# A fold with a tile of its own for its odd half, the last fold's transposition one unit later, and another order of VectorE's maxima and low parts where the attention fills

## The chip, the cores and the metric

The program runs on all 8 cores of one Trainium2 chip, four on each of its two dies. Every core computes the whole first block of the model and then its own 128 tokens of the second block; no core waits for another. The time of an execution is the device time of the slowest core, in microseconds (us). The engines of a core have short names below: PE is TensorE's matmuls, PEld its weight loads, DVE is VectorE, ACT is ScalarE, POOL is GpSimd, SP the queue that issues most transfers.

## The reference, cut to what matters

Two blocks of a transformer in float32, batch 1, 1024 tokens of width 1024. The change touches two stages of the first block, its Fourier branch and its attention.

```python
u = rmsnorm(h, norm_g)                      # h: 16 meta tokens and 1024 tokens, 1040 positions
proj = u @ w_in                             # f_in, f_gate (512 each), q (512), k, v (128 each), a_gate (512)

# Fourier branch: a transform over the 1040 positions and over 64 channels, real part
fr = real(fftn(f_in, axes=(position, channel), norm="ortho"))
f_out = (fr @ w_fmix + b_fmix) * silu(f_gate)

# attention: 8 query heads of 64 on 2 key heads, over all 1040 positions
s = (rope(rmsnorm(q)) @ rope(rmsnorm(k)).T) * 64 ** -0.5
a_out = (softmax(s) @ v) * silu(a_gate)
h = h + concat(f_out, a_out) @ w_out        # then a final rmsnorm
# second block: stick-breaking attention, a convolution, a gated feed-forward layer
```

## The kernel before

The program is written engine by engine, with semaphores set by hand. Each engine works through a list in a fixed order, so an instruction that waits holds up everything behind it in that list. A float32 product is made of three fast ones: each operand is split in a high part (the rounded value, mostly made by ScalarE, at times by GpSimd) and a low part (what is left, mostly made by VectorE), and `three` (lines 755 to 758) multiplies high by high, high by low and low by high. So nearly every result of TensorE passes through ScalarE for its high part and through VectorE for its low part before TensorE can use it again.

**The fold.** The transform over positions uses symmetry. `fold(f)`, f from 0 to 3, runs on VectorE for one tile of 128 channels: it adds position n to position 1040 - n into the tile FEVEN (line 2054) and takes their difference in place, over the first half of `u`, which is a view of the tile FRAW (line 2055); then it folds each of the two halves once more into FSUM (lines 2057, 2058). `turn_folded(f)` on TensorE transposes FSUM (lines 863, 866), `folded_hi(f)` on ScalarE and `folded_lo(f)` on VectorE (lines 2067, 2071) make the high and low parts. After the third of them TensorE starts the transform proper: for each of two halves h, eight units in the order DFT_ORDER, seven matmuls each, the last of which is line 925; ScalarE (line 1543) and VectorE (line 2137) split each unit's result. The constant LAST_FOLD_AT says ahead of which unit of the first half the fourth transposition stands in TensorE's list, and also ahead of which unit's split `folded_hi(3)` and `folded_lo(3)` stand in the lists of ScalarE and VectorE. The fourth transposition waits until the low parts of the third tile are done. Units 6 and 7 (the last column tile) are the first that need the low parts of the fourth. Ahead of its split of unit 2, VectorE waits until the fourth transposition has read FSUM, since the results take its place. GpSimd splits the next weight chunk at the same time (lines 624 to 627); line 627 reads two operands from SBUF.

**The attention.** The work goes in 16 blocks of one head and 512 queries. For a block, `score_rows(i)` (line 1024, three matmuls of 348 columns, four times a block) computes scores with queries in rows; `minimum(i)` on VectorE (line 2246) takes the extremum of each row (q is held with its sign turned, so the code calls the maxima minima). The four results of a block go through a transfer into a row of the tile q_hi_and_min. Then `score_columns(b, j)`, j from 0 to 4 (lines 1043, 1044), computes scores again, less the extremum, with keys in rows; ScalarE takes the exponential twice, once in full (`probs_full`, line 1680) and once rounded (`probs_hi`, line 1696), VectorE makes the low part (`probs_lo`, line 2259, both operands in SBUF), and `attend(b, j)` (lines 1063 to 1065) multiplies by the values. Of the fourth key pair, j = 3, GpSimd makes both parts (`last_probs`, lines 660, 662). `score_rows(i)` waits for `minimum(i - 1)`, since both use the same banks of PSUM; VectorE's `minimum(i)` waits for `score_rows(i)`.

**The fill of the attention.** Extrema run two blocks ahead (AHEAD), so 12 of them are taken before the loop over blocks. They lie between the last products of the attention's gate: `fm_unit` for the gate's last chunk is cut in two halves of 24 matmuls each (lines 756 to 758), and `gate_half_step` puts score rows 4, 5, 7 and 8 and two sets of score columns between its matmuls. After the second half TensorE goes on with score rows 9, score columns (0, 4), score rows 10, `attend(0, 0)`, score rows 11 and then the loop over blocks, which begins with `score_columns(1, 0)` and `attend(0, 1)`. Both gate halves share bank 3 of PSUM with the attention's sums: `a_gate_half(0)` and `a_gate_half(1)` on VectorE (line 2234) free it, each after three steps on ScalarE (lines 1640 to 1642); `attend(0, 0)` waits for the second of them. VectorE's list for the fill, written by hand, is what the change reorders.

Of the kernel before, what the change touches and what calls it, by code (L numbers as in the profile page):

```python
# [16 lines left out]
ALU = mybir.AluOpType  # L17
# [4 lines left out]
P = 128  # L22
# [5 lines left out]
POS = N_TOK + META  # L28
# [6 lines left out]
FOLD = POS // 2  # L35
# [64 lines left out]
FIN = [(0, 0), (1, 0), (2, 0), (0, 1), (1, 1), (2, 1), (3, 0), (3, 1)] + [(f, c) for f in range(4) for c in (2, 3)]  # L100
FIN_MM = [sum(c < 3 for _, c in FIN[:n + 1]) for n in range(len(FIN))]
DFT_ORDER = [(0, 0), (0, 1), (1, 0), (1, 1), (0, 2), (1, 2), (0, 3), (1, 3)]
LAST_FOLD_AT = 3
FIN_TILES = {2: (2, 3), 4: (4,), 5: (5,), 6: (6,), 7: (7,)}


# [122 lines left out]
def two_block_kernel(nc, a, weights, const, own, scratch, out):  # L229
    ctx = ExitStack()  # L230
    with ctx:
# [4 lines left out]
        def at(name, shape, first, dt=F32):  # L236
            size = int(np.prod(shape[1:]))
            assert first + size <= TOP, (name, first + size, TOP)
            return nc.alloc_sbuf_tensor_at(name, shape, dt, offset=base + 4 * first)
# [22 lines left out]
        R2 = A0 + 17408  # L262
# [19 lines left out]
        GAINS = at("qk_gains", [P, 2, DH], R2 + 12448)  # L282
        FSUM = at("fold_sum", [P, 2, 2, FOLDS], R2 + 11296)
        FEVEN = at("fold_even", [P, FOLD + 1], R2 + 19456)
        TAIL = at("dft_tail", [P, 4, HALF], R2 + 13384, F32R)
        FRAW = at("f_in_t", [P, 4, POS], R2 + 14424)
        VROW = at("vector_rows", [VROWS, 3, P], R2 + 18584)
# [1687 lines left out]
        def _(v):  # L1975
# [10 lines left out]
            def link(ins):  # L1986
                v.wait_ge(S["v_chain"], mark(ins))
# [59 lines left out]
            def fold(f):  # L2047
                if f >= 2:
                    v.wait_ge(S["ft_mm"], 3 * (f - 1))
                v.wait_ge(S["fi_free"], 10 + 2 * f)  # L2050
                u, both = FRAW[:, f, :], FSUM[:, f % 2, :, :]
                m = QUARTER + 1
                mark(v.tensor_copy(FEVEN[:, 0:FOLD + 1:FOLD], u[:, 0:FOLD + 1:FOLD]))
                link(v.tensor_tensor(FEVEN[:, 1:FOLD], u[:, 1:FOLD], u[:, POS - 1:FOLD:-1], ALU.add))
                link(v.tensor_tensor(u[:, 1:FOLD], u[:, 1:FOLD], u[:, POS - 1:FOLD:-1], ALU.subtract))
                for kind, (y, ops) in enumerate(((FEVEN, (ALU.subtract, ALU.add)), (u, (ALU.add, ALU.subtract)))):
                    mark(v.tensor_tensor(both[:, kind, 0:m], y[:, 0:m], y[:, QUARTER:FOLD + 1][:, ::-1], ops[0]))
                    v.tensor_tensor(both[:, kind, m:2 * m], y[:, 0:m][:, ::-1], y[:, QUARTER:FOLD + 1],
                                    ops[1]).then_inc(S["fold_sum"], 1)
                v.wait_ge(S["fold_sum"], 2 * f + 2)  # L2060
# [51 lines left out]
            for q in range(2):  # L2112
# [4 lines left out]
                mark(v.tensor_tensor(ROPE[:, 2 * q + 1, :, :].rearrange("p t (f e) -> p t f e", e=2),  # L2117
                                     ROPER[:, 1, :, :].rearrange("p t (f e) -> p t f e", e=2), swapped, ALU.mult))
            v.wait_ge(S["v_chain"], chain[0])
            fold(0)  # L2120
            fold(1)
            folded_lo(0)
            fold(2)
# [4 lines left out]
            for h in range(2):  # L2128
                for m in range(8):
                    n = T_DFT + 16 * h + m  # L2130
                    kind, ct = DFT_ORDER[m]
# [109 lines left out]
            def minimum(i):  # L2241
                b = i // 4
                v.wait_ge(S["sc_mm"], i + 1)
                if b >= AHEAD + 1 and i % 4 == 0:
                    v.wait_ge(S[f"qb_in{(b - AHEAD - 1) % 2}"], 80 * ((b - AHEAD - 1) // 2 + 1))
                v.tensor_reduce(NM[:, b % (AHEAD + 1), i % 4:i % 4 + 1], PB[:, 0:3, 0:KPART], mybir.AxisListType.XY,  # L2246
                                ALU.min).then_inc(S["sc_max"], 1)
# [30 lines left out]
            minimum(4)  # L2278
            minimum(5)
            a_gate_half(0)  # L2280
            minimum(6)
            probs_lo(0, 0)
            minimum(7)
            probs_lo(0, 1)
            minimum(8)
            probs_lo(0, 2)
            minimum(9)
            minimum(10)
            a_gate_half(1)
            minimum(11)  # L2290
            for b in range(1, BLOCKS):
                later = b + AHEAD < BLOCKS
# [380 lines left out]
```

## Time and profile before

| | |
|---|---|
| median of 3 timed runs | 949.6 us (948.85 to 949.62) |
| profiled execution, its own time | 924.8 us |
| its span, slowest core (core 5) | 923.0 us, so 1.8 us lie around it |
| spans of the other cores | 917.8 to 922.9 us |
| mean granted TensorE clock | 0.991 to 0.993 of full speed on all cores |
| busy: PE, DVE, ACT, POOL | 97%, 62%, 45%, 27% of the span |

The profile records one execution; times in it are microseconds from the start of the span, so a row that begins with 280.04 starts 280.04 us into it. The timed runs take 24.8 us more than the profiled execution; which stage they spend it in no row shows. A difference between two kernels is worked out in the profiled execution and carried over to the median as it is.

### The profile page before, as it was taken

To read this page: it belongs to the slowest core of one execution; us is meant where nothing else is said; L and a number is where in the kernel's file an instruction comes from. 1 tells how busy PE (TensorE), PEld (TensorE's weight loads), DVE (VectorE), ACT (ScalarE), POOL (GpSimd) and SP (SyncE) were. 2 spreads that over 40 slices of the span, in tenths; PEclk is the share of its full clock that TensorE was granted. 3 is DMA by queue.
4 is the path that set the end of the run, shared out by engine and by line. 5 is a ranking of instruction groups with operands and counts; after the bars stand their busy time and mean duration, and the time that the engine had idled before them with its cause. 6 is when DMAs were issued, how large, how long until landed. Compare 5 with 4: busy or idle time off the path is not lost.

```text
span 923.0 us, 13465 instructions; the slowest of 8 cores (917.8 to 923.0 us)
## 1 busy us (share of the span) xinstructions
PE 891.4 (97%) x5280; PEld 755.4 (82%) x5280; DVE 574.5 (62%) x882; ACT 412.0 (45%) x714; POOL 246.8 (27%) x214
## 2 busy tenths in 40 slices
PE   6998999999997999999999999999999999999996
PEld 5998997888875777777778877888888978999995
DVE  5678583377644999999971048721777542276666
ACT  6424351122233777777770035431444422364444
POOL 3223633305423344444430605232200000000001
PEclk9999999999997999999999999999999999999999
DMA  7221302301231110311103334623322775999950
GB/s 240 79 75 47 92 25 91 111 5 50 87 103 58 29 23 19 100 38 24 24 0 114 115 115 153 196 64 119 92 90 67 222 261 173 333 343 342 342 179 23
DMA packets 38821, 107.56 MB, mean 117 GB/s; under 512 B 13847, under 2 KB 14259, under 8 KB 34919
## 3 DMA queue, kind: packets, MB, share of 16 engines
q1 hardware_dynamic: 31543, 86.04, 29.9%
q10 hardware_dynamic: 7040, 20.13, 6.4%
q8 instruction: 42, 0.69, 0.3%
q0 software_dynamic: 176, 0.54, 0.2%
q14 instruction: 20, 0.16, 0.1%
HBM read 95.65 MB, written 8.91 MB: 113 GB/s over the span
## 4 chain that ended last, share of the span: by engine, by line
PE 85%; DVE 6%; ACT 3%; issue 3%; POOL 2%; DMA 1%; ACTq 0%; DVEq 0%; POOLq 0%
PE psum L756 13%; PE psum L757 13%; PE psum L758 13%; PE psum L1349 9%; PE psum L1187 6%; PE psum L1043 3%; PE psum L1044 3%; PE psum L1063 3%; PE psum L1024 3%; PE psum L1065 3%; PE psum L1064 3%; PE psum L1286 2%; PE psum L1335 2%; POOL w_ring L627 1%; PE psum L767 1%
## 5 line engine op out<-in xcount | busy, mean ns | idle before, releaser
L627 POOL TENSOR_TENSOR w_ring<-w_staging,w_ring 128x1024 fp32r<-128x1024 f32 (+1 forms) x38 | 90.6, 2384 | 3.2
L756 PE MATMUL psum<-u,w_ring 128*128 128x260 f32 (+1 forms) x256 | 89.0, 348 | 1.9 <-DVE u L2023 0.9
L2246 DVE TENSOR_REDUCE min_columns<-psum 128x1 fp32r<-128x1044 f32 x64 | 79.6, 1244 | 17.9 <-PE psum L1024 16.9
L757 PE MATMUL psum<-u,w_ring 128*128 128x260 f32 (+1 forms) x256 | 87.2, 341 | 0.0
L758 PE MATMUL psum<-u,w_ring 128*128 128x260 f32 (+1 forms) x256 | 87.1, 340 | 0.0
L624 POOL TENSOR_TENSOR w_ring<-w_staging,zero 128x8 fp32r<-128x8 f32 x38 | 10.2, 268 | 276.1 <-PE psum L758 236.7
L1349 PEld LDWEIGHTS psum<-x_times_gain,own_w 128*128 128x128 f32 x704 | 81.8, 190 | 1.6
L1349 PE MATMUL psum<-x_times_gain,own_w 128*128 128x130 f32 x704 | 82.2, 274 | 0.0
L1680 ACT ACTIVATE probs_t_full<-psum 128x1024 f32<-128x1024 f32 x64 | 63.7, 1023 | 27.9 <-PE psum L1044 20.0
L736 POOL TENSOR_TENSOR ffn_mid<-up_conv 128x128 f32<-128x128 f32 x21 | 9.6, 457 | 234.5 <-ACT up_conv L1924 147.6
L2259 DVE TENSOR_TENSOR probs_t<-probs_t_full,probs_t 128x1024 fp32r<-128x1024 f32 x49 | 60.5, 1258 | 11.9 <-PE psum L758 6.0
L1187 PE MATMUL psum<-h_own_t,own_w 128*128 128x130 f32 (+1 forms) x512 | 60.2, 276 | 0.4 <-ACT merge_gates L1821 0.4
L1187 PEld LDWEIGHTS psum<-h_own_t,own_w 128*128 128x128 f32 x512 | 58.8, 191 | 2.2 <-issue 1.3
L756 PEld LDWEIGHTS psum<-u,w_ring 128*128 128x128 f32 x256 | 48.3, 189 | 8.8 <-DVE u L2023 1.1
L1063 PE MATMUL psum<-probs_t,v_hi_ones_lo 128*128 128x512 f32 x128 | 52.1, 407 | 2.3 <-DVE gate_e L2234 1.9
L660 POOL TENSOR_SCALAR probs_t<-probs_t_full 128x1024 fp32r<-128x1024 f32 x15 | 23.2, 1549 | 113.4 <-ACT probs_t_full L1680 75.1
L758 PEld LDWEIGHTS psum<-u,w_ring 128*128 128x128 f32 x256 | 48.4, 189 | 5.8
L757 PEld LDWEIGHTS psum<-u,w_ring 128*128 128x128 f32 x256 | 48.3, 189 | 5.4 <-issue 0.2
L1696 ACT ACTIVATE probs_t<-psum 128x1024 fp32r<-128x1024 f32 x49 | 49.9, 1020 | 4.5 <-PE psum L1044 3.1
L1043 PE MATMUL psum<-q_stack,k_hi_hi 128*128 128x512 f32 x128 | 51.2, 400 | 0.0
L1044 PE MATMUL psum<-q_hi_and_min,k_lo_and_minus_one 65*128 65x512 f32 x128 | 51.1, 400 | 0.0
L1065 PE MATMUL psum<-probs_t,v_hi_ones_lo 128*128 128x512 f32 x128 | 50.9, 398 | 0.0
(319 smaller groups left out, 2222.1 us busy)
## 6 DMA issues: line engine op xcount, KB each, us to landing
own_w<-weights_up SPq DMA_DIRECT2D x22, 1024.0 KB, 13.7
w_staging<-weights_split SPq DMA_DIRECT2D x33, 512.0 KB, 3.8
own_w<-weights_in SPq DMA_DIRECT2D x32, 512.0 KB, 4.5
own_w<-in_w_down SPq DMA_DIRECT2D x11, 1024.0 KB, 11.2
x_again<-in_x ACTq DMA_DIRECT2D x16, 256.0 KB, 2.8
scratch_x<-h ACTq DMA_DIRECT2D x8, 512.0 KB, 2.8
own_w<-weights_br SPq DMA_DIRECT2D x4, 1024.0 KB, 9.5
own_w<-weights_out SPq DMA_DIRECT2D x4, 1024.0 KB, 10.9
```

What stands on the lines that cost most here:

```text
L627: pool.tensor_tensor(lo[:, 0:width], WS[:, s, 0:width], plain(hi[:, 0:width]), ALU.subtract).then_inc(S["w_split"], 1)
L756: pe.matmul(dst, sh, mh, start=first, stop=False)
L757: pe.matmul(dst, sh, ml, start=False, stop=False)
L758: return pe.matmul(dst, sl, mh, start=False, stop=last)
L1043: pe.matmul(dst, kh, QS[:, 2 * f + r, cols], start=True, stop=False)
L1044: ins = pe.matmul(dst, kb, QB[0:DH + 1, b % 2, :], start=False, stop=True)
L1063: pe.matmul(dst, VV[:, kt, g, 0:P], ph, start=kt == 0, stop=False)
L1065: ins = pe.matmul(dst, VV[:, kt, g, 0:P], pl, start=False, stop=kt == TT - 1)
L1187: ins = pe.matmul(unit_bank(u)[:, 0:OWN - first], OW[own_slot(n)][:, P * k:P * k + P], A2O[:, k, first:OWN], start=k == 0, stop=k == KT - 1)
L1349: return pe.matmul(own_bank(m), OW[own_slot(CHUNK_OF["up", m // 2])][:, first:first + P], XG[:, k, :], start=k == 0, stop=k == KT - 1)
L1680: act.activation(PX[p % 3][:, :], scores_of(b, j), ACT.Exp, scale=-1.0).then_inc(S["sc_exp"], 1)
L2246: v.tensor_reduce(NM[:, b % (AHEAD + 1), i % 4:i % 4 + 1], PB[:, 0:3, 0:KPART], mybir.AxisListType.XY, ALU.min).then_inc(S["sc_max"], 1)
```

## The change

The odd half of a fold goes to a new tile, FODD, of its own; two of its columns, which the subtraction does not write, are set to zero once ahead of the first fold. LAST_FOLD_AT goes from 3 to 4 and moves three things at once: the fourth transposition on TensorE, its high part on ScalarE and its low part on VectorE. In the fill, VectorE takes extrema 6, 7 and 8 ahead of the first low part, and the second half of the gate ahead of the second low part.

```diff
-LAST_FOLD_AT = 3
+LAST_FOLD_AT = 4
...
+        FODD = at("fold_odd", [P, FOLD + 1], R2 + 18584)
...
                 link(v.tensor_tensor(FEVEN[:, 1:FOLD], u[:, 1:FOLD], u[:, POS - 1:FOLD:-1], ALU.add))
-                link(v.tensor_tensor(u[:, 1:FOLD], u[:, 1:FOLD], u[:, POS - 1:FOLD:-1], ALU.subtract))
-                for kind, (y, ops) in enumerate(((FEVEN, (ALU.subtract, ALU.add)), (u, (ALU.add, ALU.subtract)))):
+                link(v.tensor_tensor(FODD[:, 1:FOLD], u[:, 1:FOLD], u[:, POS - 1:FOLD:-1], ALU.subtract))
+                for kind, (y, ops) in enumerate(((FEVEN, (ALU.subtract, ALU.add)), (FODD, (ALU.add, ALU.subtract)))):
...
+            link(v.memset(FODD[:, 0:FOLD + 1:FOLD], 0.0))
             fold(0)
...
             a_gate_half(0)
-            minimum(6)
+            for i in range(6, 9):
+                minimum(i)
             probs_lo(0, 0)
-            minimum(7)
+            minimum(9)
+            a_gate_half(1)
             probs_lo(0, 1)
-            minimum(8)
+            minimum(10)
             probs_lo(0, 2)
-            minimum(9)
-            minimum(10)
-            a_gate_half(1)
             minimum(11)
```

On VectorE, where the attention fills, the kernel before has this from the first half of the gate (gate_e) on; min_columns are the extrema, probs_t the low parts of the probabilities.

```order
L2234 TENSOR_TENSOR gate_e_118<-psum,gate_e_118 128x512
L2246 TENSOR_REDUCE min_columns<-psum 128x1
L2259 TENSOR_TENSOR probs_t<-probs_t_full_104,probs_t 128x1024
L2246 TENSOR_REDUCE min_columns<-psum 128x1
L2259 TENSOR_TENSOR probs_t<-probs_t_full_105,probs_t 128x1024
L2246 TENSOR_REDUCE min_columns<-psum 128x1
L2259 TENSOR_TENSOR probs_t<-probs_t_full_106,probs_t 128x1024
L2246 TENSOR_REDUCE min_columns<-psum 128x1 x2
L2234 TENSOR_TENSOR gate_e_118<-psum,gate_e_118 128x512
L2246 TENSOR_REDUCE min_columns<-psum 128x1
```

The changed kernel has this in the same place (its line numbers are up to two higher).

```order
L2236 TENSOR_TENSOR gate_e_119<-psum,gate_e_119 128x512
L2248 TENSOR_REDUCE min_columns<-psum 128x1 x3
L2261 TENSOR_TENSOR probs_t<-probs_t_full_105,probs_t 128x1024
L2248 TENSOR_REDUCE min_columns<-psum 128x1
L2236 TENSOR_TENSOR gate_e_119<-psum,gate_e_119 128x512
L2261 TENSOR_TENSOR probs_t<-probs_t_full_106,probs_t 128x1024
L2248 TENSOR_REDUCE min_columns<-psum 128x1
L2261 TENSOR_TENSOR probs_t<-probs_t_full_107,probs_t 128x1024
L2248 TENSOR_REDUCE min_columns<-psum 128x1
```

Extrema 7 and 8 have moved ahead of the first low part, and the second half of the gate ahead of the second low part; extremum 10, which stood ahead of the gate's second half, now stands behind it and behind the second low part.

On TensorE, at the start of the transform, the kernel before has the fourth transposition (fold_sum) after the third unit, whose last rows head this piece.

```order
L758 MATMUL psum<-w_ring,f_in 128x260
L925 MATMUL psum<-dft_tail,f_in_rest 128x260
L863 MATMUL psum<-ident,fold_sum 128x128 x8
L866 MATMUL psum<-ident,fold_sum 10x128 x2
L756 MATMUL psum<-w_ring,f_in 128x260
```

The changed kernel, from the same row on:

```order
L759 MATMUL psum<-w_ring,f_in 128x260
L926 MATMUL psum<-dft_tail,f_in_rest 128x260
L757 MATMUL psum<-w_ring,f_in 128x260
L758 MATMUL psum<-w_ring,f_in 128x260
L759 MATMUL psum<-w_ring,f_in 128x260
L757 MATMUL psum<-w_ring,f_in 128x260
L758 MATMUL psum<-w_ring,f_in 128x260
L759 MATMUL psum<-w_ring,f_in 128x260
L926 MATMUL psum<-dft_tail,f_in_rest 128x260
L864 MATMUL psum<-ident,fold_sum 128x128 x8
L867 MATMUL psum<-ident,fold_sum 10x128 x2
L757 MATMUL psum<-w_ring,f_in 128x260
```

One unit of seven matmuls has moved ahead of the transposition. On VectorE the low part of that unit (dft) has moved ahead of the low parts of the fourth tile (f_in); before:

```order
L2137 TENSOR_TENSOR dft<-psum,dft 128x260 x3
L2067 TENSOR_TENSOR f_in<-psum,f_in 128x4x128 x2
L2071 TENSOR_TENSOR f_in_rest<-psum,f_in_rest 10x2x128
L2137 TENSOR_TENSOR dft<-psum,dft 128x260 x5
L2146 TENSOR_TENSOR f_out<-channel_a,psum 128x252
```

and in the changed kernel:

```order
L2139 TENSOR_TENSOR dft<-psum,dft 128x260 x4
L2068 TENSOR_TENSOR f_in<-psum,f_in 128x4x128 x2
L2072 TENSOR_TENSOR f_in_rest<-psum,f_in_rest 10x2x128
L2139 TENSOR_TENSOR dft<-psum,dft 128x260 x4
L2148 TENSOR_TENSOR f_out<-channel_a,psum 128x252
```

The low parts of the fourth tile have one more instruction ahead of them.

## Rows read from the trace of the kernel before

**Rows 1.** The page: span of the slowest core, with those of all.

```profile
span 923.0 us, 13465 instructions; the slowest of 8 cores (917.8 to 923.0 us)
```

**Rows 2.** Stretches: length; busy PE, PEld, DVE, ACT, POOL; granted clock; DMA; GB/s.

```profile
280.00:292.00 12.00, 5.88 (x19) 3.69 (x17) 8.59 (x8) 4.72 (x7) 1.73 (x2) 0.80 0.14 45
292.00:298.00 6.00, 5.65 (x15) 4.41 (x16) 2.08 (x3) 0.20 (x1) 5.24 (x4) 0.55 0.22 87
298.00:488.00 190.00, 189.46 (x855) 147.26 (x854) 171.43 (x134) 144.56 (x180) 83.31 (x44) 1.00 0.15 34
488.00:923.00 435.00, 425.22 (x2809) 368.31 (x2808) 217.81 (x409) 163.17 (x311) 63.35 (x77) 1.00 0.54 177
```

**Rows 3.** TensorE in the fill: start, duration, instruction [idle before it <- ended by].

```profile
268.45 0.64 PE L1024 MATMUL psum<-k_hi_hi,q_stack 128*128 128x348 f32 x3
...
275.61 0.63 PE L1024 MATMUL psum<-k_hi_hi,q_stack 128*128 128x348 f32 x3
276.08 0.40 PE L756 MATMUL psum<-u,w_ring 128*128 128x512 f32 x1
...
280.04 0.39 PE L758 MATMUL psum<-u,w_ring 128*128 128x512 f32 x1
282.97 0.75 PE L1024 MATMUL psum<-k_hi_hi,q_stack 128*128 128x348 f32 x3 [2.54 <-DVE min_columns L2246]
...
285.95 1.07 PE L1024 MATMUL psum<-k_hi_hi,q_stack 128*128 128x348 f32 x3
...
292.35 0.79 PE L1063 MATMUL psum<-probs_t,v_hi_ones_lo 128*128 128x512 f32 x1 [1.93 <-DVE gate_e L2234]
...
295.08 1.07 PE L1024 MATMUL psum<-k_hi_hi,q_stack 128*128 128x348 f32 x3
...
297.55 0.40 PE L1063 MATMUL psum<-probs_t,v_hi_ones_lo 128*128 128x512 f32 x1
```

**Rows 4.** VectorE in the fill, in order of time.

```profile
269.13 1.25 DVE L2246 TENSOR_REDUCE min_columns<-psum 128x1 fp32r<-128x1044 f32 x1 [1.68 <-PE psum L1024]
...
280.54 1.23 DVE L2259 TENSOR_TENSOR probs_t<-probs_t_full,probs_t 128x1024 fp32r<-128x1024 f32 x1 [6.04 <-PE psum L758]
281.68 1.24 DVE L2246 TENSOR_REDUCE min_columns<-psum 128x1 fp32r<-128x1044 f32 x1
...
291.62 0.68 DVE L2234 TENSOR_TENSOR gate_e<-psum,gate_e 128x512 f32<-128x512 f32 x1
```

**Rows 5.** ScalarE in the fill: an exponential, and the gate's last step.

```profile
286.19 1.02 ACT L1680 ACTIVATE probs_t_full<-psum 128x1024 f32<-128x1024 f32 x1 [7.04 <-PE psum L758]
...
288.49 0.63 ACT L1642 ACTIVATE gate_e<-gate_e 128x512 f32<-128x512 f32 x1
```

**Rows 6.** GpSimd's second pass over the fourth key pair, in the fill.

```profile
291.32 2.39 POOL L662 TENSOR_TENSOR probs_t<-probs_t_full,probs_t 128x1024 fp32r<-128x1024 f32 x1
```

**Rows 7.** VectorE from the first fold's subtraction to the fourth tile's low parts.

```profile
60.23 0.70 DVE L2055 TENSOR_TENSOR f_in_t<-f_in_t 128x519 f32<-128x519 f32 x1
...
77.07 1.69 DVE L2055 TENSOR_TENSOR f_in_t<-f_in_t 128x519 f32<-128x519 f32 x1
...
84.62 1.28 DVE L2067 TENSOR_TENSOR f_in<-psum,f_in 128x512 fp32r<-128x512 f32 x2
...
86.37 0.43 DVE L2137 TENSOR_TENSOR dft<-psum,dft 128x260 fp32r<-128x260 f32 x1
```

**Rows 8.** GpSimd beside the fourth fold: the last pass of a weight split.

```profile
76.50 1.70 POOL L627 TENSOR_TENSOR w_ring<-w_staging,w_ring 128x520 fp32r<-128x520 f32 x1
```

**Rows 9.** TensorE at the fourth transposition and after: first rows of units 3, 4, 6.

```profile
82.07 1.74 PE L863 MATMUL psum<-ident,fold_sum 128*128 128x128 f32 x8 [2.97 <-DVE f_in_rest L2071]
...
83.89 0.56 PE L756 MATMUL psum<-w_ring,f_in 128*128 128x260 f32 x1
...
85.55 0.39 PE L756 MATMUL psum<-w_ring,f_in 128*128 128x260 f32 x1
...
87.35 0.28 PE L756 MATMUL psum<-w_ring,f_in 128*128 128x260 f32 x1
```

## The prediction

> **What bounds the kernel now.** I read the spans first [rows 1]: 923.0 us for the slowest core and 917.8 for the fastest, so one core can stand for all. The profiled execution took 924.8 us, so 1.8 lie around the span; the median of the timed runs is 949.6. I subtract the same difference from both.
>
> Then the stretches [rows 2]. From 298 to 488, in the attention's loop, TensorE is busy 189.46 of 190 us, and from 488 to the end 425.22 of 435, at full clock. TensorE is the bound there, so what reaches it earlier at 298 ends earlier by as much, unless something with a clock of its own steps in. The exception is the fill just ahead: in 280 to 292 TensorE is busy 5.88 of 12 us, and from 292 to 298 it is busy but at a granted clock of 0.55, which is nearly all at the lower of its two levels (1.2 instead of 2.4 GHz).
>
> Then TensorE in the fill, in order of time [rows 3]. The reader should look at the brackets. It stops at 280.04 and goes on at 282.97, after 2.54 us in which it waited for an extremum of VectorE; `attend(0, 0)` starts at 292.35, after 1.93 us for the second half of the gate. VectorE's rows [rows 4] say why: at 280.54 it starts a low part after 6.04 us without work, and the extremum for which TensorE waits stands right behind it, at 281.68. Score rows 7, which this extremum takes in, were there from 275.61 on [rows 3]. So the order of VectorE's list makes the wait, not its speed.
>
> The same view at the fourth fold shows the other stall: TensorE sits idle for 2.97 us until 82.07 [rows 9], until the low parts of the third tile are done, while unit 3 of the transform, for which everything is ready, stands behind the transposition.
>
> **The fill, step by step.** I write new times on the old time scale and leave the fold's share out.
>
> Prices. An extremum starts 0.68 after its score rows (268.45 to 269.13) and takes 1.24; after a low part VectorE's next instruction starts 1.14 later (280.54 to 281.68) [rows 3, 4]. Three score rows' matmuls take 0.47 (275.61 to 276.08). Between 276.08 and 280.04 lie 17 matmuls, 0.25 apart on the mean, small waits included [rows 3].
>
> Extremum 7 now follows its score rows at once: 275.61 + 0.68 + 1.24 = 277.53. Score rows 8 wait for nothing and start at 280.04 + 0.25 = 280.29. Extremum 8 runs from 280.97 to 282.21. TensorE meanwhile does the last six matmuls of the gate, 280.76 to 282.26, so score rows 9 follow without a wait. Extremum 9 comes behind the first low part, from 283.3 to 284.5; nothing that ends last hangs on it.
>
> The last matmul of the gate frees ScalarE. Before, from that end (285.95) to the start of the exponential it took 0.24, and from there to the end of the gate's last step 2.93 (286.19 to 288.49 + 0.63) [rows 3, 5]. Now that is 282.26 + 0.24 + 2.93 = 285.43. VectorE is free by then, its gate half takes 0.68 [rows 4] and `attend(0, 0)` starts 0.05 behind it, as before (292.30 to 292.35): 286.16 instead of 292.35, **6.19 earlier**.
>
> What is late next: extremum 10, which now stands behind that gate half and the second low part. It runs from 285.43 + 0.60 + 1.14 = 287.17 to 288.41 (0.60 is the gate's 0.68 less the overlap of about 0.09 that successive rows show). Score rows 11 wait for it. `attend(0, 0)` took 2.73 at the lower clock (292.35 to 295.08) [rows 3] and would end at 288.89, behind the extremum. From score rows 11 to `attend(0, 1)` it took 2.47 (295.08 to 297.55), so the loop is reached at 291.36 instead of 297.55, again 6.19 earlier. That is for the lower clock. At full clock `attend(0, 0)` ends at 287.66, TensorE waits for extremum 10 until 288.46, and score rows and columns take 0.47 + 4 x 0.25: 289.93, or 7.62 earlier.
>
> I take the lower clock, 6.2. The new fill still has gaps (some 0.7 at 282.8, 0.3 at 284.2, 1.1 before 286.16, worked out from the steps above), less than 280 to 292 had with its 6.12 idle, but close together; before, the clock fell around gaps of 2.54 and 1.93.
>
> GpSimd steps in here too. Its second pass began 5.13 behind the exponential (286.19 to 291.32) and took 2.39 [rows 5, 6]; now it would run from 287.6 to 290.0, or 0.8 later where the second low part holds it up. The third low part wants to start at 288.3. Whichever comes second waits (next part). If it is VectorE, extremum 11 ends at 292.4 to 293.1; score rows 12 want it at 292.86 at the lower clock, so it costs 0 to 0.3, but 1.0 to 1.7 at full clock. So the fill is worth 5.9 to 7.6.
>
> **The fold.** The subtraction in a tile of its own: the first fold's took 0.70 in place, with GpSimd at rest; the fourth took 1.69, and ended 0.56 behind a pass of GpSimd (76.50 + 1.70) with two operands in SBUF [rows 7, 8]. The write's place is the same in both. The new tile changes neither what VectorE reads nor GpSimd's pass, so I price it at nothing; the other bound is the whole difference, 0.99, on the path to 82.07. The Trainium skill ("SBUF — State Buffer", section "SBUF: two separate sides") says that a VectorE instruction with two SBUF inputs and a GpSimd instruction that reads SBUF take one pair of ports as an exclusive lock, for the whole instruction. By that rule a new tile saves 0, by the reading that writing in place is slow it saves 0.99; the trace agrees with the rule (0.70 alone, 1.69 beside GpSimd).
>
> The zeroing of two columns stands once ahead of the first fold, 22 us before the stall at 82.07, with ScalarE's copies and TensorE's products between. Its bound is nothing to 0.70, the price of a whole subtraction; I take nothing, since VectorE's later folds wait for TensorE's products and not for each other.
>
> The transposition one unit later: it starts at 82.07 as before, and unit 3 runs in the idle time ahead of it. Unit 4 takes its place at 83.89, unit 5 starts at 85.55 and ends 0.90 later, half of the 1.80 that the two units up to 87.35 took: 86.45 [rows 9]. Unit 6 needs the low parts of the fourth tile. They ended at 86.37, and now have one more low part, 0.43, ahead of them (they began at 84.62) [rows 7]: 86.80, and 86.85 for TensorE. So unit 6 starts at 86.85 instead of 87.35, **0.5 earlier**. Bounds: nothing, if VectorE comes half a microsecond later still; 1.66, unit 3's whole price at the lower clock (83.89 to 85.55).
>
> **Sum.** 6.2 + 0.5 = 6.7: the profiled execution at 918.1, the median at **942.9 us**.
>
> **Rivals.**
>
> *The clock stays up in the fill.* 7.6 + 0.5 = 8.1, or 941.5. For it: less idle time in all. Against it: before, the low stretch went on to 297 although TensorE had been at work since 292.35 [rows 2, 3]. Chance 0.18.
>
> *GpSimd's passes hold VectorE twice in the new fill,* at the third low part and at one more operation with two SBUF operands: 2.39 more on the way to score rows 12, so 4.3 are left, 945.3. For it: the new order puts two low parts where GpSimd splits. Against it: extrema read PSUM and pass freely. Chance 0.13.
>
> *The subtraction in place was itself slow.* All 0.99 arrives at 82.07: 7.7, or 941.9. The row with 0.70 speaks against it. Chance 0.04.
>
> *It does not arrive.* A later stage waits for something that does not move; TensorE idles 9.8 us from 488 on [rows 2], which could take up 6.7. But those transfers are started by TensorE's own progress. 949.6, chance 0.05.
>
> *Slower: VectorE becomes the bound of the attention's loop.* It is busy 171.43 of 190 us from 298 to 488 [rows 2], so 18.6 are spare over some 15 blocks, 1.24 a block. If the fill leaves GpSimd's pass in step with a low part in every block, that is 15 x 2.39 = 35.9, less 18.6, less 6.7: 10.6 slower, 960.2. It decides from (18.6 + 6.7) / 15 = 1.7 a block on. Against it: each block's pass follows an exponential that follows TensorE, so the loop sets its own step, whatever the fill did. Chance 0.04.
>
> **How the numbers follow.** The forecast has 0.56. From 940.2 (the clock up, 7.6, and the fold's 1.66 with it) to 945.6 (just past the twice-held case) lie the forecast, the clock, GpSimd and the slow write, 0.91 together; narrower would drop a case. 0.2% is 1.9 us, about what a measurement of this kernel can tell from no change. Faster by more than that: the same four, 0.91. Within it: 0.05. Slower: 0.04.
>
> **What would show it.** Of the steps: extremum 7 starts within a microsecond of its score rows; no wait of TensorE inside the gate's second half; `attend(0, 0)` starts some 6.2 earlier against the second gate half's first matmul, and the loop's `attend(0, 1)` too; the granted clock is low in a part of the fill; TensorE's idle time ahead of the fourth transposition is 2.1 instead of 2.97; the fourth subtraction still takes about 1.7. Wrong would be: a low part of 2 us or more ahead of extremum 11 that holds score rows 12, idle time of TensorE within the loop, or a shift at 298 that is gone at the end.

## The result, and the profile after

| | before | after |
|---|---|---|
| first comparison, median of 10 executions each | 948.94 us (924.79 to 1011.71) | 942.84 us (942.21 to 1004.56) |
| both kernels on one chip of the experiments, executions with the clock kept | 925.68 us (15 of 23) | 919.78 us (5 of 6) |
| ratio there, 95% interval | | 0.9932 (0.9918 to 0.9946) |
| mean span of the cores that kept the clock there | 921.7 us (e1, 90 cores) | 916.1 us (e4, 46 cores) |

In the executions near 942 us some pairs of cores run for some 160 us near their end at a granted clock of 0.81 and end some 24 us after the others (first rows below); executions of the kernel before at 947 to 948 us, timed for the experiments, have pairs that end as late, at a mean clock of 0.96. The first comparison took its ratio from two executions of the kernel before without such cores, 925 us each, against none of the changed kernel, which made it 1.019 (1.0166 to 1.0215). From here on only cores and executions that kept the clock are compared. There the change is worth 5.7 us of mean span and 6.3 us by the ratio (0.0068 of 925.7). The forecast was 6.7.

The first view sums the late stretches of the changed kernel's profile for two of its cores (length; busy PE, PEld, DVE, ACT, POOL with instructions; granted clock; DMA share; GB/s).

```profile
core 0: us, PE busy (x) PEld busy (x) DVE busy (x) ACT busy (x) POOL busy (x), PEclk, DMA share, GB/s
...
800.00:860.00 60.00, 60.00 (x473) 57.30 (x473) 40.37 (x108) 31.65 (x68) 5.49 (x12) 1.00 0.99 329
...
core 4: us, PE busy (x) PEld busy (x) DVE busy (x) ACT busy (x) POOL busy (x), PEclk, DMA share, GB/s
...
800.00:860.00 60.00, 60.00 (x411) 58.14 (x411) 32.03 (x85) 26.91 (x58) 4.13 (x9) 0.81 0.76 278
```

TensorE is busy all the time on both cores, but core 4 gets through 411 matmuls where core 0 gets through 473. Core 4's span is 940.4 us, core 0's 914.0. So the rows of after that answer to those of before are taken from core 0. First TensorE, from the fourth transposition through the fill to the first matmul of the up projection (start, duration, instruction, idle time before it and what ended it).

```profile
79.86 1.09 PE L864 MATMUL psum<-ident,fold_sum 128*128 128x128 f32 x8 [2.12 <-DVE f_in_rest L2072]
...
83.67 0.39 PE L757 MATMUL psum<-w_ring,f_in 128*128 128x260 f32 x1 [0.81 <-DVE f_in_rest L2072]
...
271.97 0.63 PE L1025 MATMUL psum<-k_hi_hi,q_stack 128*128 128x348 f32 x3
...
280.88 0.74 PE L1025 MATMUL psum<-k_hi_hi,q_stack 128*128 128x348 f32 x3 [0.44 <-DVE min_columns L2248]
...
282.39 0.50 PE L1064 MATMUL psum<-probs_t,v_hi_ones_lo 128*128 128x512 f32 x1 [0.77 <-DVE gate_e L2236]
...
284.67 0.74 PE L1025 MATMUL psum<-k_hi_hi,q_stack 128*128 128x348 f32 x3 [0.61 <-DVE min_columns L2248]
...
286.19 0.40 PE L1064 MATMUL psum<-probs_t,v_hi_ones_lo 128*128 128x512 f32 x1
...
289.16 0.75 PE L1025 MATMUL psum<-k_hi_hi,q_stack 128*128 128x348 f32 x3 [1.40 <-DVE min_columns L2248]
...
293.82 0.64 PE L1025 MATMUL psum<-k_hi_hi,q_stack 128*128 128x348 f32 x3
...
296.79 0.75 PE L1025 MATMUL psum<-k_hi_hi,q_stack 128*128 128x348 f32 x3 [0.45 <-DVE min_columns L2248]
...
793.90 0.83 PE L1350 MATMUL psum<-x_times_gain,own_w 128*128 128x130 f32 x6
```

Score rows 7 start at 271.97 here and at 275.61 before [rows 3], so 3.64 added to a time of this list puts it on the old scale. Most of the 3.64 lies between the two cores and not between the kernels (score rows 7 start from 271.00 to 276.54 on the eight cores before, from 271.55 to 274.44 after), so the table shows what is gained from score rows 7 on:

| TensorE starts | before | after, old scale | shift |
|---|---|---|---|
| `attend(0, 0)` | 292.35 | 286.03 | -6.3 |
| the loop's `attend(0, 1)` | 297.55 | 289.83 | -7.7 |
| score rows 12 | 298.94 | 292.80 | -6.1 |
| score rows 13 | 303.37 | 297.46 | -5.9 |
| score rows 14 | 305.72 | 300.43 | -5.3 |
| score rows 20 | 322.96 | 317.69 | -5.3 |
| the up projection | 802.83 | 797.54 | -5.3 |

So 7.7 us arrive at the loop, 2.4 of them are given back within its first block, and the rest stays: from the up projection to the end of the span it takes 120 us in both (802.83 to 923.0, 793.90 to 914.0). Where they go stands in VectorE's list, with the fourth fold's subtraction in the first row.

```profile
74.85 1.69 DVE L2056 TENSOR_TENSOR fold_odd<-f_in_t 128x519 f32<-128x519 f32 x1
...
272.64 1.25 DVE L2248 TENSOR_REDUCE min_columns<-psum 128x1 fp32r<-128x1044 f32 x1 [1.78 <-PE psum L1025]
...
281.64 0.69 DVE L2236 TENSOR_TENSOR gate_e<-psum,gate_e 128x512 f32<-128x512 f32 x1 [0.82 <-ACT gate_e L1643]
282.25 1.22 DVE L2261 TENSOR_TENSOR probs_t<-probs_t_full,probs_t 128x1024 fp32r<-128x1024 f32 x1
283.38 1.24 DVE L2248 TENSOR_REDUCE min_columns<-psum 128x1 fp32r<-128x1044 f32 x1
284.53 3.41 DVE L2261 TENSOR_TENSOR probs_t<-probs_t_full,probs_t 128x1024 fp32r<-128x1024 f32 x1
287.87 1.23 DVE L2248 TENSOR_REDUCE min_columns<-psum 128x1 fp32r<-128x1044 f32 x1
289.13 2.90 DVE L2255 TENSOR_TENSOR probs_t_meta<-probs_t_meta_full,probs_t_meta 16x512 fp32r<-16x512 f32 x1
```

The same stretch on GpSimd:

```profile
282.68 1.69 POOL L661 TENSOR_SCALAR probs_t<-probs_t_full 128x1024 fp32r<-128x1024 f32 x1 [17.43 <-ACT probs_t_full L1681]
284.45 2.42 POOL L663 TENSOR_TENSOR probs_t<-probs_t_full,probs_t 128x1024 fp32r<-128x1024 f32 x1
...
289.09 2.39 POOL L628 TENSOR_TENSOR w_ring<-w_staging,w_ring 128x1024 fp32r<-128x1024 f32 x1
```

The third low part (284.53) takes 3.41 us where the second takes 1.22, and ends 1.07 behind GpSimd's second pass (284.45 + 2.42). So it seems to have done its own work only when the pass was over, which e5 tests. Extremum 11 (287.87) stands behind it and TensorE waits 1.40 for that. The low part of the columns for the meta tokens (289.13, the columns part below) takes 2.90 beside the weight split at 289.09. Before it took 0.68, with GpSimd at rest (its split had ended at 297.33):

```profile
297.47 0.68 DVE L2253 TENSOR_TENSOR probs_t_meta<-probs_t_meta_full,probs_t_meta 16x512 fp32r<-16x512 f32 x1
```

The sums by stretch (columns as in [rows 2]):

```profile
286.00:292.00 6.00, 4.60 (x21) 3.17 (x19) 5.97 (x3) 3.00 (x4) 5.40 (x4) 1.00 0.00 0
292.00:298.00 6.00, 5.55 (x26) 4.09 (x25) 5.72 (x7) 4.62 (x6) 0.00 (x0) 1.00 0.43 110
298.00:488.00 190.00, 189.47 (x853) 147.40 (x852) 167.29 (x131) 137.04 (x172) 83.67 (x44) 1.00 0.16 40
```

From 286 to 298 VectorE counts as busy 11.69 of 12 us, part of it held, and TensorE is the one that waits. From 298 on it is as in [rows 2]: TensorE without idle time.

### The profile page after: what moved, and what is told of

Its sections match the earlier page's. It is cut to its first block, busy times and chain, and to the rows that moved or that the text cites. A ratio compares the mean times of both kernels' runs of the same rounds, so it can differ in the third digit from the quotient of the medians.

```text
span 940.4 us, 13466 instructions; the slowest of 8 cores (914.0 to 940.4 us)
## 1 busy us (share of the span) xinstructions
PE 914.0 (97%) x5280; PEld 778.4 (83%) x5280; DVE 578.3 (61%) x883; ACT 412.4 (44%) x714; POOL 248.7 (26%) x214
## 4 chain that ended last, share of the span: by engine, by line
PE 84%; DVE 6%; ACT 3%; issue 3%; DMA 1%; POOL 1%; ACTq 0%; DVEq 0%; POOLq 0%
PE psum L757 13%; PE psum L758 13%; PE psum L759 13%; PE psum L1350 10%; PE psum L1188 5%; PE psum L1044 3%; PE psum L1045 3%; PE psum L1064 3%; PE psum L1025 3%; PE psum L1066 3%; PE psum L1065 3%; PE psum L1336 2%; PE psum L1287 2%; PE psum L768 1%; PE psum L981 1%
## 5 line engine op out<-in xcount | busy, mean ns | idle before, releaser
L1350 PEld LDWEIGHTS psum<-x_times_gain,own_w 128*128 128x128 f32 x704 | 97.2, 221 | 1.6
L1350 PE MATMUL psum<-x_times_gain,own_w 128*128 128x130 f32 x704 | 97.5, 306 | 0.0
L2261 DVE TENSOR_TENSOR probs_t<-probs_t_full,probs_t 128x1024 fp32r<-128x1024 f32 x49 | 63.3, 1317 | 3.2 <-ACT probs_t_full L1681 2.6
L1065 PE MATMUL psum<-probs_t,v_hi_ones_lo 128*64 128x512 f32 x128 | 50.9, 397 | 0.0
```

The source lines that it names most:

```text
L1065: pe.matmul(dst[0:DH, :], VV[:, kt, g, P:P + DH], ph, start=False, stop=False)
L1350: return pe.matmul(own_bank(m), OW[own_slot(CHUNK_OF["up", m // 2])][:, first:first + P], XG[:, k, :], start=k == 0, stop=k == KT - 1)
```

## The experiments

All kernels were timed beside the kernel before, on four chips; its executions with the clock kept have medians of 925.68, 925.41, 925.68 and 925.58 us beside e1 to e4, e5 to e8, e9 to e11 and e12, and its cores mean spans of 921.7 to 921.9 us there, so spans can be compared across these chips. The table has what was measured: the median of the executions with the clock kept (how many of all), the ratio to the kernel before, the mean span of the cores that kept the clock (95% of that mean: 0.3 to 0.5 either way).

| | edit | us | ratio (95%) | mean span |
|---|---|---|---|---|
| e1 | kernel before | 925.55 (9 of 12) | 1.0013 (0.9981 to 1.0045) | 921.7 |
| e2 | fill alone | 921.38 (4 of 6) | 0.9949 (0.9933 to 0.9965) | 916.9 |
| e3 | fold alone | 924.84 (11 of 12) | 0.9979 (0.9954 to 1.0004) | 921.2 |
| e4 | both | 919.78 (5 of 6) | 0.9932 (0.9918 to 0.9946) | 916.1 |
| e5 | e4, extremum 11 earlier | 919.06 (5 of 5) | 0.9929 (0.9915 to 0.9943) | 915.2 |
| e6 | e4, extrema 10, 11 earlier | 918.81 (4 of 8) | 0.9924 (0.9908 to 0.9940) | 915.1 |
| e7 | e4, split behind fold | 918.09 (5 of 6) | 0.9919 (0.9904 to 0.9933) | 914.4 |
| e8 | e6 and e7 | 917.39 (3 of 6) | 0.9911 (0.9892 to 0.9930) | 913.6 |
| e9 | e5 and e7 | 917.61 (5 of 5) | 0.9912 (0.9899 to 0.9926) | 913.7 |
| e10 | e9, fold in place | 917.41 (4 of 6) | 0.9909 (0.9894 to 0.9924) | 913.7 |
| e11 | late transposition alone | 925.35 (10 of 12) | 1.0009 (0.9982 to 1.0036) | 921.3 |
| e12 | e9, split later in the loop | 925.34 (11 of 12) | 0.9993 (0.9984 to 1.0002) | 920.6 |

**e1, the kernel before again.** No edit.

> The kernel before, unchanged, to see what its cores do beside the others on one chip. Theory A (the lower granted clock late in the span belongs to the chip and the execution, not to the change): in most executions some pairs of cores come out near a mean granted clock of 0.965, 24 us longer than the rest, so the slowest core takes 946 to 950; the cores that keep the clock take 917 to 923. Theory B (the change brings the lower clock): the slowest core takes 924 to 926 in most executions, and no pair of cores shows 0.965.

Neither theory as it was put: 3 of 12 executions have a pair of cores at a mean clock of 0.96 (938 to 948 us), and so does 1 of 6 of e4 (942.86). So the lower clock comes with the kernel before too, and the changed kernel mostly runs without it on this chip: theory B falls. What decides when it comes is open.

**e2, the fill alone.**

```diff
-            minimum(6)
+            for i in range(6, 9):
+                minimum(i)
             probs_lo(0, 0)
-            minimum(7)
+            minimum(9)
+            a_gate_half(1)
             probs_lo(0, 1)
-            minimum(8)
+            minimum(10)
             probs_lo(0, 2)
-            minimum(9)
-            minimum(10)
-            a_gate_half(1)
             minimum(11)
```

> Only VectorE's new order in the fill; the fold as before. Forecast of the prediction: 6.2 us shorter on cores that keep the clock (median near 915 against some 921 before), bounds 5.9 to 7.6; TensorE's fourth transposition as before. Theory B: all of the lower clock late in the span comes with this part, in every execution at least one pair of cores near 0.965. Rival (the fold's part carries the gain): under 2 us.

4.8 us of mean span and 4.7 by the ratio: less than the 6.2 forecast, and under its lower bound of 5.9. On the mean of the eight cores of the profile, score rows 6 to 13 take 25.3 us instead of 31.1 in e1, and score rows 13 to 60 take 140.3 instead of 139.6. So the fill gains 5.8, and the loop gives 0.7 of it back.

**e3, the fold alone.**

```diff
-LAST_FOLD_AT = 3
+LAST_FOLD_AT = 4
...
-                link(v.tensor_tensor(u[:, 1:FOLD], u[:, 1:FOLD], u[:, POS - 1:FOLD:-1], ALU.subtract))
+                link(v.tensor_tensor(FODD[:, 1:FOLD], u[:, 1:FOLD], u[:, POS - 1:FOLD:-1], ALU.subtract))
...
+            link(v.memset(FODD[:, 0:FOLD + 1:FOLD], 0.0))
```

> Only the fold's parts: the tile of its own, the zeroed columns and the last transposition one unit later; the fill as before. Forecast: 0.5 us shorter on cores that keep the clock (bounds 0 to 1.66), so within the noise of the times, but TensorE's idle time ahead of the fourth transposition is 2.1 instead of 2.97 and the fourth subtraction still takes about 1.7. Rival (writing in place was itself slow): the fourth subtraction takes about 0.7 and the gain is 1.5. Theory B: no pair of cores near 0.965.

0.5 us of mean span, as forecast, but no more than the noise of these means and of the ratio. Idle time ahead of the fourth transposition is 2.12 on four cores and 1.70 to 1.72 on the four where the third fold came off without a hold. VectorE's four subtractions on core 5, all with the tile of their own:

```profile
62.31 1.68 DVE L2056 TENSOR_TENSOR fold_odd<-f_in_t 128x519 f32<-128x519 f32 x1
...
66.32 0.70 DVE L2056 TENSOR_TENSOR fold_odd<-f_in_t 128x519 f32<-128x519 f32 x1
...
72.28 0.70 DVE L2056 TENSOR_TENSOR fold_odd<-f_in_t 128x519 f32<-128x519 f32 x1
...
77.69 1.69 DVE L2056 TENSOR_TENSOR fold_odd<-f_in_t 128x519 f32<-128x519 f32 x1
```

The fourth takes 1.69 on all eight cores, so the rival on writing in place falls here already.

**e4, both again.** The changed kernel as it is.

> The changed kernel again, on the same chip as the other three. Cores that keep the clock: 914 to 918, the sum of the two parts (6.2 + 0.5) below e1. Theory A: the share of executions with pairs of cores near 0.965 is that of e1, and the slowest cores of both differ by 6 to 7 us. Theory B: pairs near 0.965 here in every execution and hardly in e1.

5.7 us of mean span, e2 and e3 together 5.3: the two parts add. Theory A's 6 to 7 is missed by a little.

**e5, extremum 11 ahead of the third low part.** This and the next two are edits to the changed kernel.

```diff
             minimum(10)
-            probs_lo(0, 2)
             minimum(11)
+            probs_lo(0, 2)
```

> The changed kernel, but VectorE takes extremum 11 ahead of the third low part. Theory A (GpSimd's pass of 2.4 us holds the third low part, which took 3.42 us instead of 1.22, and extremum 11 stands behind it): extremum 11 ends 2.5 us earlier, TensorE's wait of 1.42 us ahead of score rows 12 is gone, and 1.0 to 1.6 us of it are left at the end (median 918.2 to 918.9 against 919.8). Rival B (VectorE simply has too much work in the loop's first block, whatever the order): TensorE waits as long one place later, and the time is that of the changed kernel within 0.3 us.

VectorE on core 4:

```profile
287.01 1.25 DVE L2248 TENSOR_REDUCE min_columns<-psum 128x1 fp32r<-128x1044 f32 x1 [0.84 <-PE psum L1025]
288.17 1.32 DVE L2261 TENSOR_TENSOR probs_t<-probs_t_full,probs_t 128x1024 fp32r<-128x1024 f32 x1
289.52 1.57 DVE L2255 TENSOR_TENSOR probs_t_meta<-probs_t_meta_full,probs_t_meta 16x512 fp32r<-16x512 f32 x1
```

and GpSimd there:

```profile
286.00 2.41 POOL L663 TENSOR_TENSOR probs_t<-probs_t_full,probs_t 128x1024 fp32r<-128x1024 f32 x1
```

The extremum runs beside the pass at its usual 1.25, the low part behind it at 1.32 instead of 3.42, and TensorE does not wait ahead of score rows 12. So theory A on the hold is shown. It pays on five cores only: from score rows 6 to 13 they take 23.4 to 23.5 us instead of 25.3, and the other three, whose granted clock in 262 to 300 is 0.96 and not 1.00, take 25.1 to 25.2. With VectorE no longer late, TensorE's clock decides. Of the 1.8 on the five, 1.3 to 1.5 are left at score rows 20 (1.3 on the median of the eight), as the wait ahead of score rows 14 grows from some 0.46 to some 0.7; the mean span falls by 0.9, a little under the range given.

**e6, extrema 10 and 11 ahead of the second and third low part.**

```diff
-            probs_lo(0, 1)
             minimum(10)
-            probs_lo(0, 2)
+            probs_lo(0, 1)
             minimum(11)
+            probs_lo(0, 2)
```

> The changed kernel, but VectorE takes extremum 10 ahead of the second low part and extremum 11 ahead of the third. Theory A: TensorE's waits ahead of score rows 11 (0.62) and 12 (1.42) are both gone, score rows 12 start 2.4 us earlier against score rows 6, and 1.5 to 2.4 us of it are left at the end (median 917.4 to 918.3). Rival B: the same gain as with extremum 11 alone, or none, since the low parts come as much later.

Score rows 12 start 2.5 us earlier on the median core, as theory A has it, but 0.9 is left from score rows 16 on, less than e5's 1.3, and the mean span is that of e5. TensorE on core 0 shows where it went:

```profile
296.08 0.75 PE L1025 MATMUL psum<-k_hi_hi,q_stack 128*128 128x348 f32 x3 [1.38 <-DVE min_columns L2248]
```

That is score rows 14. Rival B is right about this edit: the low parts come later and the wait with them.

**e7, GpSimd's split behind the fourth fold.**

```diff
                 if c == C_FIN:
                     pool.wait_ge(S["v_chain"], REFINE * 3)
+                if c == C_DFT + 3:
+                    pool.wait_ge(S["fold_sum"], 8)
```

> The changed kernel, but GpSimd starts its last weight split of this stage only when the fourth fold is done, so that its pass no longer lies beside the fourth subtraction. Theory A (the pass holds the subtraction): the fourth subtraction takes 0.70 instead of 1.69, TensorE's idle time ahead of the fourth transposition falls from 2.12 to about 1.1, and 0.7 to 1.0 us are left at the end (median 918.8 to 919.1). Rival C (the fourth subtraction is slow for itself, by its tile or what it reads): still 1.69, and no gain; or the later split delays the transform's second half.

VectorE's third and fourth subtraction, core 1:

```profile
70.65 1.70 DVE L2058 TENSOR_TENSOR fold_odd<-f_in_t 128x519 f32<-128x519 f32 x1
...
77.22 0.70 DVE L2058 TENSOR_TENSOR fold_odd<-f_in_t 128x519 f32<-128x519 f32 x1
```

and TensorE's fourth transposition there:

```profile
81.23 1.09 PE L866 MATMUL psum<-ident,fold_sum 128*128 128x128 f32 x8 [0.88 <-DVE f_in_rest L2074]
```

The third still has a pass beside it, the fourth not. 0.70 on all eight cores, the idle time falls by 1.24 (2.12 to 0.88; 0.99 of it is the subtraction, and the copy ahead of it starts what follows 0.26 sooner, taking 0.17 instead of 0.43), and 1.7 us of mean span are gained, more than the 1.0 of the subtraction. Part of the rest goes with the granted clock behind the gap: from 78 to 95 us it is 1.00 on all 32 cores of e7, e8, e9 and e12 (gap of 0.5 to 0.9), on 24 of 48 with the late transposition and the pass beside the fold (after, e3 to e6 and e11, gap of 1.7 to 2.1; from one to all eight in single profiles), and on 3 of 24 with the longest gap (before, e1 and e2, 2.6 to 3.0). From the fourth transposition to score rows 6 it takes 188.7 us in e7, 189.1 on the mean of those 48 cores and 190.2 on that of the 24.

**e8, e6 and e7 together.** The two diffs above.

> Both together: extrema 10 and 11 ahead of the second and third low parts, and GpSimd's split behind the fourth fold. Theory A: the two gains add, 2.2 to 3.4 us under the changed kernel (median 916.4 to 917.6). Rivals B and C: as the changed kernel, 919.8.

2.5 us of mean span under e4, e6 and e7 alone 1.0 and 1.7: they add.

**e9, e5 and e7 together.** The two diffs above.

> The changed kernel with extremum 11 ahead of the third low part and GpSimd's split behind the fourth fold, the two edits that paid most alone (0.9 and 2.1 us of mean span). If they add, as they lie in different stages: mean span near 913.3 against 916.3 for the changed kernel, median 917 or a little under. If the second takes what the first gave: 918.

913.7 us of mean span and 917.61: 2.4 under e4, and no better than e8. Both beat the kernel before by 0.9% and the changed kernel by 0.2%.

**e10, e9 with the subtraction in place.**

```diff
-                link(v.tensor_tensor(FODD[:, 1:FOLD], u[:, 1:FOLD], u[:, POS - 1:FOLD:-1], ALU.subtract))
+                link(v.tensor_tensor(u[:, 1:FOLD], u[:, 1:FOLD], u[:, POS - 1:FOLD:-1], ALU.subtract))
...
-            link(v.memset(FODD[:, 0:FOLD + 1:FOLD], 0.0))
```

> The same, but with the subtraction of the second fold in place again: no tile of its own and no zeroed columns. Theory A (the tile is worth nothing; only GpSimd's pass beside it makes the subtraction slow): the fourth subtraction takes 0.70 in place too, and the time is that with the tile within 0.3 us. Rival C (writing in place is slow): the fourth subtraction above 1 us, TensorE's idle time ahead of the fourth transposition longer by as much, and up to 1 us slower.

The fourth subtraction on core 7, in place:

```profile
74.55 0.70 DVE L2057 TENSOR_TENSOR f_in_t<-f_in_t 128x519 f32<-128x519 f32 x1
```

0.70 on all eight cores, and the same mean span as e9. The tile is worth nothing; rival C falls.

**e11, the late transposition alone.** The first line of e3's diff on the kernel before.

> The kernel before, with the last transposition one unit later and nothing else. Theory A: this alone carries the fold's gain, with TensorE's idle time ahead of the fourth transposition at 2.12, and a mean span from the fourth transposition to score rows 6 some 1.0 us shorter than before; the tile adds nothing to it. Rival C: idle time still 2.97, or half the gain.

Idle time 2.10 to 2.12 on six cores and 1.70 on the two where the third fold was not held; from the fourth transposition to score rows 6 it takes 189.2 on the mean, 189.8 in e1; mean span 0.4 shorter, which is as much as e3 has and within the noise of the times. Theory A holds, with 0.6 for the 1.0 that it named.

**e12, e9 with GpSimd's split later in the loop's first block.**

```diff
                     c = C_OUT + 3
+                    pool.wait_ge(S["pt_lo"], 6)
                     split(c, c % 2, *slot(c), WCH, 16 * (c // 2 + 1), c - 3)
```

> The kernel of e9, with GpSimd's one weight split of the loop's first block put behind VectorE's first five low parts and the columns part (it waits for six of them). Theory A (GpSimd's passes are what gives back part of the fill's gain in the loop's first block): the columns part takes 0.7 instead of 1.57, the next two low parts 2.35 instead of 3.29, TensorE's wait of 0.72 ahead of score rows 14 is gone, and 0.5 to 0.9 us are left at the end (mean span near 913.0 against 913.7 for e9). Rival B (VectorE has too much work there, whatever GpSimd does): the wait comes back at score rows 15 or in the second block, where the split then lies, and the mean span is that of e9 within 0.3 us.

Up to score rows 15 theory A holds: against score rows 6 they start 1.1 us earlier than in e9 on cores with a clock of 1.00 in the fill and 1.8 earlier on the others, the columns part takes 0.68, and no wait is left ahead of score rows 14. Then TensorE stops, 5.6 to 6.1 us on every core; core 1:

```profile
302.89 0.77 PE L1047 MATMUL psum<-q_stack,k_hi_hi 128*128 128x512 f32 x1 [6.08 <-DMA q_hi_and_min<-min_columns]
```

SP's list on that core, and, in the second fence, the same transfers in e9, core 1:

```profile
295.74 0.33 SPq L532 DMA_DIRECT2D w_staging<-weights_split  x1
296.12 0.51 SPq L541 DMA_DIRECT2D q_hi_and_min<-q_stack  x1
296.67 2.47 SPq L548 DMA_DIRECT2D q_hi_and_min<-min_columns  x4
```

```profile
290.62 0.33 SPq L532 DMA_DIRECT2D w_staging<-weights_split  x1
291.00 0.51 SPq L541 DMA_DIRECT2D q_hi_and_min<-q_stack  x1
291.55 2.47 SPq L548 DMA_DIRECT2D q_hi_and_min<-min_columns  x4
```

The next weight load waits for the split that frees its staging tile, and the extrema's transfers for block 2 stand behind that load in SP's queue: 5.1 us later by these rows, 4.4 against the score rows 6 of each kernel. The mean span is 6.9 longer than that of e9. So GpSimd's split does give back part of the fill's gain, but it can't be moved alone.

## Why the prediction was right or wrong

**The offset of 24.8 us was no property of the kernel.** The step that failed first is "I subtract the same difference from both". The forecast median of 942.9 met the 942.84 of the first comparison only because both kernels mostly ran there with the lowered clock on some cores; on the chips of the experiments both mostly kept it, and the changed kernel took 919.8, far below the range; that the first median was met is luck. Why the lower clock comes stays open; that it comes with either kernel, and with either may stay away, e1 and e4 show. What carried over was the difference: 948.9 to 942.8 and 925.7 to 919.8, 6.1 and 5.9 by the medians, and a ratio of 0.9932, with the forecast's 918.1 / 924.8 = 0.9928 inside its interval. The direction was right and the size nearly; two terms behind them were not.

**The fill, up to `attend(0, 0)`: right.** Extremum 7 starts 0.67 after its score rows (271.97 to 272.64), TensorE does not wait inside the gate's second half, and `attend(0, 0)` starts at 286.03 on the old scale, forecast 286.16.

**"I take the lower clock, 6.2": wrong.** Core 0's clock is 1.00 throughout the fill, as on four more cores; three have 0.96 from 262 to 300. `attend(0, 1)` came 7.7 earlier, which is the rival with the clock up (7.62). But the term of 6.2 hit score rows 12 (-6.1) by another way: extremum 11, held with the third low part, ends at 292.74 on the old scale (forecast 292.4 to 293.1), and TensorE waits for it. Where the clock did fall, on core 0 of e4, score rows 12 start 20.61 us after score rows 6, and on core 4 with the clock up 20.60. So in the changed kernel it is VectorE behind GpSimd that sets the loop's start, at either clock; e5, which takes the hold away, is the first where the clock tells. The prediction had priced this hold, at 1.0 to 1.7 for the full clock, and 1.6 were lost (7.7 to 6.1); e5 gets them back at score rows 12 (19.05 instead of 20.60 after score rows 6). But its upper bound of 7.6 and the rival's 8.1 leave this price out: with it the fill is worth 5.9 to 6.6 at full clock.

**"What reaches it earlier at 298 ends earlier by as much": wrong by 0.8.** The shift of 6.1 at score rows 12 is 5.3 from score rows 14 on. [Rows 2] shows a loop without idle time and VectorE busy 171 of 190 us, but those were sums over 15 blocks; the loop's first block, which now follows a crowded fill, was not looked at apart. There GpSimd's split met the columns part (2.90 instead of 0.68); in e12, where the split comes later, it takes 0.68 and the wait ahead of score rows 14 is gone. The fill was worth 5.3 on these cores and 4.8 by the mean span of e2, under the lower bound of 5.9. The rival that GpSimd's passes hold VectorE twice had the mechanism. That its 2.39 met the 2.4 lost is chance: it counted one more whole pass, taken from 6.7, and the 2.4 are 1.6 at the third low part and 0.8 at the columns part, taken from 7.7. The prediction gave each of the two rivals a chance of its own and none to both at once.

**The fold: right in the waits, too small behind them.** 2.12 of idle time (forecast 2.1), the subtraction still 1.69, no gain from the tile (e10) or loss from zeroing two columns (0.06 us in e3's list), and 0.4 to 0.5 us of mean span alone (e11, e3), forecast 0.5. On cores where the clock stayed up behind the shorter gap, unit 6 starts 3.81 after the transposition (79.86 to 83.67) instead of 5.28 [rows 9], where the forecast at the lower clock was 86.85 - 82.07 = 4.78; over all cores the stretch to score rows 6 gains 1.0. So the sum, worked out at the lower clock, left out that the shorter gap keeps the clock up on more cores. The mean spans show 0.5 of it alone (e3) and 0.8 on top of the fill (916.9 in e2, 916.1 in e4); their noise can't tell these apart.

**The rest.** "It does not arrive" and the slower rival fell: TensorE has no idle time from 298 to 488, and VectorE is busy 167 of 190 us.

## What to carry to other kernels

An offset between timed and profiled executions that no row explains may not be there the next time: forecast the difference, and say what could change the offset. When a wait is taken out ahead of a loop, follow the engines behind the next one through the loop's first block, at either clock, with the passes of every engine that can hold them: rivals that can happen together need a case together. Instructions that read PSUM can be put where another engine's pass would hold a low part. A split that is moved takes along the load that waits for its staging tile, and everything behind that load in its queue.

## What the runs showed of the hardware

A VectorE instruction with two operands in SBUF and a GpSimd pass on SBUF exclude each other in both directions: the low part took 3.41 instead of 1.22 beside a pass that began 0.08 ahead of it, and GpSimd's first pass, with one operand, took 1.69 when VectorE's low part had begun 0.43 ahead of it and 1.04 when none had (e6). An extremum, which reads PSUM, took 1.25 in the middle of a pass (e5). The Trainium skill ("SBUF — State Buffer", section "SBUF: two separate sides") says that whichever starts first has the shared ports for its whole instruction; these rows agree.

The clock of 0.81 came to cores in pairs: in the profile of after, cores 2 to 5 have it from about 770 to 929 us and cores 0, 1, 6 and 7 do not, two of each die; in that of e10, cores 0 and 1 have it from 22 to 181 us, so it is not bound to one stage. The Trainium skill ("TensorE: Matmul & The Clock Gate", Part 1, section "Seeing it yourself") tells of a limiter that takes a whole die to 13/16 of the clock; the trace agrees on the level, 0.81, but not that it is the whole die, and here the trace decides. Whole dies do occur: in an execution of the kernel before beside e11, cores 4 to 7 end at 1005.8 to 1017.4 us, at mean clocks of 0.83 to 0.86.
